# A tenth place for streamed expert weights: the rows' buffer B1 in the ring, places handed over in another order, and the last down weights ahead of the next block's first

### Which function is being tuned?

```python
# first block
x = x + concatenate([o_da, o_sb], -1) @ w_o          # both attentions, output projection
h2 = rms_norm(x, g_ffn)
pg = softmax(h2 @ wg + bg)                            # 4 groups, the best one is taken
p_top, e_loc = top_k(softmax(le of that group), 2)    # 2 of its 8 experts
y[e] = (silu(xs @ w1[e]) * (xs @ w3[e])) @ w2[e]      # 32 experts, rows sorted by expert
x = x + sum over a row's two experts of gate * y[e]
# second block
h_lat = modulate(rms_norm(x, g_pre), sh_m, sc_m); p_lat = h_lat @ w_in_2
h_ctx = modulate(rms_norm(ctx, g_pre), csh_m, csc_m); kv_a_c, kr_c = h_ctx @ w_in_2[:, KV_COL:]
...   # latent attention, Fourier mixing, w_out, gated feed-forward of width 2816
```

### Which lines change?

- **B1 as a place** (number NSLOT+4). It joins the line at I_EXP+9, sorted as freed after turn 3, and leaves it at item I_EXP+82. Its first item (I_EXP+13, part 3 of pair 2) waits for `ga_mm` 4 (the end of gather(1)) and `xn_out` 16. An extra pass, if there is one, first reads xn back from HBM into B1.
- **h2T in B1** instead of B3a, so the four activations that write xn now wait for `lg_mm` 1, the end of the logit products. One semaphore of the router's chain (`s0_set`) is dropped; its step uses the common one.
- **Output projection in another order**: quarters 2 and 3 of both halves first, then 0 and 1 of both, so B3b is read by the first four steps only. Slot 0 is used up at `wo_lo` 6 instead of 4, slot 4 at 8 as before. DVE makes all eight additions after its eighth split.
- **SP's order ahead of the experts**: I_EXP+8 after `da_max` 32, I_EXP+5 after `od_T` 4, I_EXP+6 after `wo_mm` 16, then +3 and +4, then +7 after `wo_mm` 32.
- **The end**: parts 2 and 3 of pair 30 are transferred ahead of i1. PE does both `down_pair` of pair 30 ahead of the context products, ACT and DVE follow in their orders.

```diff
-    WO = [(0, 2), (0, 3), (0, 0), (0, 1), (1, 0), (1, 1), (1, 2), (1, 3)]
+    WO = [(0, 2), (0, 3), (1, 2), (1, 3), (0, 0), (0, 1), (1, 0), (1, 1)]
-    h2T = B3[:, 0:4096].rearrange("p (c n) -> p c n", c=8)
+    h2T = B1[:, :].rearrange("p (c n) -> p c n", c=8)
...
-    use += [(NE - 4, 2), (NE - 4, 3), (None, None), (NE - 2, 2), (NE - 2, 3)]
+    use += [(NE - 4, 2), (NE - 4, 3), (NE - 2, 2), (NE - 2, 3), (None, None)]
...
+        if i == I_EXP + 9:
+            line_up.append(NSLOT + 4)
+            freed[NSLOT + 4] = 3.5
...
+        if i == LEAVE_B1:
+            line_up.remove(NSLOT + 4)
...
-            return wo_lo, 4 * (j - I_WO) + 4
+            return wo_lo, 2 * (j - I_WO) + 6
...
         load(I_EXP)
-        for i in range(I_EXP + 1, I_EXP + 5):
+        for i in (I_EXP + 1, I_EXP + 2):
+            e.wait_ge(*consumed(before[i]))
+            load(i)
+        e.wait_ge(da_max, 32)
+        load(I_EXP + 8)
+        e.wait_ge(od_T, 4)
+        load(I_EXP + 5)
+        e.wait_ge(wo_mm, 16)
+        load(I_EXP + 6)
+        for i in (I_EXP + 3, I_EXP + 4):
             e.wait_ge(*consumed(before[i]))
             load(i)
         e.wait_ge(wo_mm, 32)
-        load(I_EXP + 5)
-        load(I_EXP + 6)
         load(I_EXP + 7)
-        e.wait_ge(lg_mm, 1)
-        load(I_EXP + 8)
...
-            e.wait_ge(*consumed(before[i]))
+            if i == first_in_B1:
+                e.wait_ge(ga_mm, 4)
+                e.wait_ge(xn_out, 16)
+            else:
+                e.wait_ge(*consumed(before[i]))
             load(i)
...
# PE, the end of the experts
         e.wait_ge(cleared, 1)
+        p = NE // 2 - 1
+        e.wait_ge(cm_add, 4 * NE - 13)
+        down_pair(p, 0)
+        e.wait_ge(cm_add, 4 * NE - 10)
+        down_pair(p, 1)
         e.wait_ge(slot_in[where[i1]], landed[i1])
-        e.wait_ge(cm_add, 4 * NE - 14)
         acc(e, P[2][:, 0:256], ...).then_inc(cx_mm, 1)
...
-        p = NE // 2 - 1
         e.wait_ge(cm_add, 4 * NE - 8)
-        down_pair(p, 0)
+        combine_half(p, 0, (0, 1, 4, 5))
         e.wait_ge(cx_act, 1)
         mm(e, P[2][:, 256:512], ones, LW[:, 0:256], True, True).then_inc(cx_mm, 1)
         e.wait_ge(cx_dve, 1)
         mm(e, P[3][64:96, 0:256], fold, kraw_c, True, True).then_inc(cx_mm, 1)
-        down_pair(p, 1)
-        combine_half(p, 0, (0, 1, 4, 5))
         combine_half(p, 1, (0, 1, 4, 5))
...
# ACT
         e.wait_ge(h2_rs, 2)
+        e.wait_ge(lg_mm, 1)
         for k in range(4):
             e.activation(xn[:, k, :], X[:, k, :], ACT.Identity, scale=rs[:, k:k + 1]).then_inc(h2n, 1)
...
# DVE, the end of the experts
-        e.wait_ge(cx_mm, 2)
-        e.tensor_copy(kraw_c, P[3][:, 0:256]).then_inc(cx_dve, 1)
+        e.wait_ge(tail_mm, 8)
+        y_low(p, 0)
+        y_low(p, 1)
+        e.wait_ge(cx_mm, 1)
         for h in range(2):
             e.wait_ge(w1_hi, h + 1)
             minus(W1L[:, 4 * h:4 * h + 4, 0:384], ...).then_inc(w1_lo, 1)
-        e.wait_ge(tail_mm, 8)
-        y_low(p, 0)
+        e.wait_ge(cx_mm, 2)
+        e.tensor_copy(kraw_c, P[3][:, 0:256]).then_inc(cx_dve, 1)
+        added_half(p, 0, (0, 1, 4, 5))
+        e.wait_ge(cx_mm, 4)
+        e.tensor_copy(KR[:, 0:256], P[3][64:96, 0:256]).then_inc(cx_dve, 1)
+        added_half(p, 1, (0, 1, 4, 5))
         e.wait_ge(cx_act, 3)
         e.wait_ge(dn_half, p + 1)
         times(KVc, P[2][:, 0:256], kvg, LW[:, 256:512], ALU.mult).then_inc(cx_dve, 1)
-        e.wait_ge(cx_mm, 4)
-        e.tensor_copy(KR[:, 0:256], P[3][64:96, 0:256]).then_inc(cx_dve, 1)
-        y_low(p, 1)
-        added_half(p, 0, (0, 1, 4, 5))
-        added_half(p, 1, (0, 1, 4, 5))
```

More of the change, by code:

```diff
@@ L356, in body @@
     order = {item_of[u]: n for n, u in enumerate(turns)}
-    FIRST_SLOTS, LAST_SLOTS, LEAVE_TO = [NSLOT + 3, 1, 2, 0, 4, NSLOT + 2, NSLOT + 1, 3, NSLOT], {i1: NSLOT + 3, i1 + 1: 1, i1 + 2: 2, iw: 0, i0: 1}, I_EXP + 61
+    FIRST_SLOTS, LAST_SLOTS, LEAVE_TO, LEAVE_B1 = [NSLOT + 3, 1, 2, 0, 4, NSLOT + 2, NSLOT + 1, 3, NSLOT], {i1 - 2: 1, i1 - 1: 2, i1: NSLOT + 3, iw: 0, i0: 1}, I_EXP + 61, I_EXP + 82
     where, before, landed = [], [], []
-    line_up, count = [], [0] * (NSLOT + 4)
+    line_up, count = [], [0] * (NSLOT + 5)
     early = [0, 1, 2, 4, 1, 0, 4, 1, 2, 4, 1, 2, 1, 2, 0, 4, 1, 2, 0, 4]
@@ L366, in body @@
             line_up = FIRST_SLOTS
-        if I_EXP + 9 <= i < iw:
+        if i == I_EXP + 9:
+            line_up.append(NSLOT + 4)
+            freed[NSLOT + 4] = 3.5
+        if I_EXP + 9 <= i < i1:
             line_up.sort(key=freed.get)
@@ L384, in body @@
     last_in_TO = max(j for j in range(len(items)) if where[j] == NSLOT + 2)
+    first_in_B1 = where.index(NSLOT + 4)
     def slot_at(i, lo, hi):
         k = where[i]
-        return ring[:, k, lo:hi] if k < NSLOT else (B3[:, 0:4096], B3[:, 4096:8192], TO, MORE)[k - NSLOT][:, lo:hi]
+        return ring[:, k, lo:hi] if k < NSLOT else (B3[:, 0:4096], B3[:, 4096:8192], TO, MORE, B1)[k - NSLOT][:, lo:hi]
     def slot(i, n, cols, at=0):
@@ L399, in body @@
     WO2 = [slot(I_OUT + h, 8, 512) for h in range(2)]
-    slot_in = [sem(f"slot{k}_in") for k in range(NSLOT + 4)]
+    slot_in = [sem(f"slot{k}_in") for k in range(NSLOT + 5)]
     x_in = [sem(f"x{t}_in") for t in range(4)]
@@ L637, in pe_pass @@
         e.wait_ge(ov_dve, 1)
+        e.wait_ge(ov_wa, 32)
         for c in range(8):
@@ L844, in out_part @@
                 if n == 2:
-                    e.wait_ge(od_lo, 4)
-                if n == 4:
                     e.wait_ge(od_out, 4)
                     e.wait_ge(da_wt, 16)
+                if n == 4:
+                    e.wait_ge(od_lo, 4)
                 e.wait_ge(wo_lo, n + 1)
+            if n == 2 and k == 3:
+                e.wait_ge(od_lo, 4)
             for c in range(2):
@@ L852, in out_part @@
                 m = three(e, P[WO_BANKS[h][k]], rh[:, 2 * (u % 2) + c, q], rl[:, 2 * (u % 2) + c, q], hi[:, c, :], lo[:, c, :],
-                          n % 4 == 0 and c == 0, n % 4 == 3 and c == 1)
+                          u == 2 and c == 0, u == 1 and c == 1)
             m.then_inc(wo_mm, 1)
@@ L1676, in scalar @@
         e.wait_ge(ov_done, 1)
+        e.wait_ge(tail_mm, 8)
+        y_high(p, 0)
+        y_high(p, 1)
+        e.wait_ge(slot_in[where[i1]], landed[i1])
+        for h in range(2):
+            e.activation(W1H[:, 4 * h:4 * h + 4, :], W1[:, 4 * h:4 * h + 4, 0:384], ACT.Copy).then_inc(w1_hi, 1)
         e.wait_ge(cx_mm, 1)
@@ L1679, in scalar @@
         e.activation(LW[:, 0:256], P[2][:, 0:256], ACT.Square).then_inc(cx_act, 1)
-        e.wait_ge(slot_in[where[i1]], landed[i1])
-        for h in range(2):
-            e.activation(W1H[:, 4 * h:4 * h + 4, :], W1[:, 4 * h:4 * h + 4, 0:384], ACT.Copy).then_inc(w1_hi, 1)
-        e.wait_ge(tail_mm, 8)
-        y_high(p, 0)
         e.wait_ge(cx_mm, 3)
@@ L1688, in scalar @@
         rsqrt(LW[:, 256:512]).then_inc(cx_act, 1)
-        y_high(p, 1)
         for k in range(4):
```

19 lines of the change are left out of this document (9 added, 10 removed).

### What does the profiler show before the change?

One profiled execution on the slowest core, in us unless ns is written; L12 is line 12 of the kernel. 1 busy time (PEld: TensorE's weight loads), 2 busy tenths in 40 slices (PEclk: granted clock), 3 DMA queues, 4 the chain that ended last, 5 costly groups with the idle time before them and its releaser, 6 DMA issues.

```text
span 1433.7 us, 16158 instructions
## 1 busy us (share of the span) xinstructions
PE 1386.6 (97%) x6524; PEld 871.9 (61%) x6524; DVE 619.8 (43%) x1104; ACT 444.1 (31%) x755; POOL 59.3 (4%) x113
## 2 busy tenths in 40 slices
PE   6999999899999999999999999999999999999998
PEld 5777775576533333333333375655678888888886
DVE  5225555835434334433343465487353232233224
ACT  4124775623010010001200263386353222223232
POOL 0000110000210001001000001000000000000000
PEclk9999999899999999999999999999999999999999
DMA  8541117618899999999999923000053313313001
GB/s 350 219 170 59 59 60 294 264 59 333 320 424 425 424 423 424 424 428 425 421 424 427 374 74 147 1 1 1 0 235 117 118 59 117 117 59 118 30 0 59
DMA packets 32371, 304.07 MB, mean 212 GB/s; under 512 B 6315, under 2 KB 6315, under 8 KB 10536
## 3 DMA queue, kind: packets, MB, share of 16 engines
q1 hardware_dynamic: 29592, 298.69, 51.6%
q0 software_dynamic: 2272, 3.52, 0.7%
q10 hardware_dynamic: 432, 0.81, 0.2%
HBM read 302.59 MB, written 4.25 MB: 214 GB/s over the span
## 4 chain that ended last, share of the span: by engine, by line
PE 86%; DMA 8%; DVE 3%; ACT 2%; issue 1%; DVEq 0%; SPq 0%; POOL 0%; ACTq 0%
PE ps L58 81%; DMA ring<-in_w 7%; PE ps L1291 2%; PE ps L1011 1%; PE ps L967 1%; DMA MORE<-in_w_gu 1%; DMA X<-in_x 0%; PE ps L678 0%; PE ps L698 0%; PE ps L880 0%; ACT WH L1856 0%; PE ps L926 0%; ACT TO L1574 0%; DVE TMP L2190 0%; DVE TMP L1974 0%
## 5 line engine op out<-in xcount | busy, mean ns | idle before, releaser
L58 PE MATMUL ps<-ring,B 128*64 128x512 f32 (+3 forms) x624 | 146.8, 589 | 2.4 <-DMA ring<-in_w 1.2
L58 PE MATMUL ps<-XH,WH 128*128 128x512 f32 (+1 forms) x368 | 140.6, 382 | 1.3 <-DVE XL L1971 0.7
L58 PE MATMUL ps<-XL,WH 128*128 128x512 f32 (+1 forms) x368 | 139.8, 380 | 0.0
L58 PE MATMUL ps<-XH,WL 128*128 128x512 f32 (+1 forms) x368 | 139.7, 380 | 0.0
L1633 ACT ACTIVATE TMP<-ps 64x512 f32<-64x512 f32 x32 | 19.0, 594 | 302.7 <-PE ps L58 301.6
L58 PE MATMUL ps<-B 128*64 128x512 f32 (+5 forms) x408 | 110.2, 555 | 0.3 <-DMA B<-in_w 0.3
L2307 DVE TENSOR_TENSOR X<-ps,X 128x512 f32<-128x512 f32 x112 | 72.2, 686 | 63.7 <-PE ps L58 63.7
L58 PEld LDWEIGHTS ps<-ring,B 128*64 128x64 f32 (+1 forms) x624 | 43.7, 137 | 78.0 <-issue 73.8
L1856 ACT ACTIVATE WH<-ring 128x2048 fp32r<-128x2048 f32 x24 | 46.0, 1918 | 126.3 <-PE ps L58 126.3
L1971 DVE TENSOR_TENSOR WL<-ring,WH 128x2048 fp32r<-128x2048 f32 x24 | 55.0, 2292 | 66.2 <-ACT WH L1856 66.2
L58 PE MATMUL ps<-ring,TMP 128*64 128x512 f32 x336 | 75.3, 594 | 5.0 <-DMA ring<-in_w 5.0
(11 more groups left out here) (365 smaller groups left out, 2442.5 us busy)
## 6 DMA issues: line engine op xcount, KB each, us to landing
ring<-in_w SPq DMA_DIRECT2D x57, 2048.0 KB, 26.9
B<-in_w SPq DMA_DIRECT2D x21, 2048.0 KB, 27.8
ring<-in_w_ada SPq DMA_DIRECT2D x12, 2048.0 KB, 8.4
MORE<-in_w SPq DMA_DIRECT2D x11, 2048.0 KB, 25.4
ring<-in_w_gu SPq DMA_DIRECT2D x8, 2048.0 KB, 8.0
TO<-in_w SPq DMA_DIRECT2D x7, 2048.0 KB, 18.9
ring<-in_w_in SPq DMA_DIRECT2D x6, 2048.0 KB, 12.2
ring<-in_w_down SPq DMA_DIRECT2D x4, 2048.0 KB, 7.3
```

The lines of the kernel that those rows point to most:

```text
L58: return e.matmul(o, l, r, start=first, stop=last, skip_group_check=True)
```

### How long did it take before?

| | us |
|---|---|
| median of 3 runs | 1434.92 (1431.44 to 1435.66) |
| the profiled execution, its own time | 1435.44 |
| its span, first to last instruction | 1433.7 |
| PE busy | 1386.6 (97%) |
| DVE busy | 619.8 (43%) |
| ACT busy | 444.1 (31%) |
| transfers | 304.07 MB, 212 GB/s on average |

### Faster or slower?

The kernel needs nearly the same time, 0.16% more.

| | before | after |
|---|---|---|
| median | 1434.07 (1431.24 to 1435.66, 12 runs) | 1435.78 (1433.08 to 1438.15, 12 runs) |
| the profiled execution, its own time | 1435.44 | 1435.17 |
| its span | 1433.7 | 1433.4 |
| PE busy | 1386.6 | 1384.9 (97%) |

The ratio of the times is 1.0016, with a 95% interval from 1.0008 to 1.0023. That is +2.3 us (+1.1 to +3.3). The kernel became a little slower, by less than the 0.3% that I had called the bound of a difference. The two profiled executions are equal within 0.3 us, so the loss can't be read from their spans; it has to be found stage by stage.

The account below looks back on a forecast made before the run. The prediction took the experts to be bound by the stream's start plus bytes at 424 GB/s. Terms of -1.0 and +1.1 us summed to +0.1: 1435.5 us against the profiled execution, 1435.0 on the median, range 1430.5 to 1438.0.

Parts of the forecast that it names:

- The stream term: Expert weight transfers: B1's first item, issued earlier at 382.9, fills part of the 383 to 390 gap; -1.0 us (0 to -3.6).
- The hand-over term: End of the experts: PE waits for KVc behind all eight DVE additions; net +1.1 us, bounds 0 and +2.4.
- Terms of 0 us: Early loads, projection order, later xn, down weights ahead of i1, extra passes, dropped semaphore: each forecast at 0 us.
- (1): Start of the stream: the item in MORE is issued at about 364.3 again; otherwise the early steps moved PE.
- (2): Early experts: an issue into B1 at 382.9, and transfers above 338 GB/s from 383 to 390 us.
- (3): Experts: 424 GB/s up to 800 us, with PE's waits for weights at 6 to 8 us.
- (4): End of the stream: the last items take near 40 us from issue to landing.
- (5): Hand-over: PE waits about 2 us for DVE's line of KVc; turn_x starts within 1.5 us of 833.3.
- (6): Hand-over: the granted clock is 1.00 after 800 us.
- A: Experts: places were the limit, so PE's 8.0 us of weight waits vanish; -6.9 us, 1428.0 us; chance 0.13.
- B: Hand-over: the clock drops behind the new wait, adding 5.0 us to the sum, 1440.0 us; chance 0.07.
- C: Gap at 383 to 390: B1 does nothing, only the hand-over counts; +1.1, 1436.0 us; shares the forecast's chance, 0.80.

Follow-up runs that it names:

- kernel 10: The changed kernel with the old hand-over, B1's first item also waiting for up_half 3, as late as the item behind it; ratio 0.9998 to the kernel before.
- kernel 4: The changed kernel with three idle products of PE put before its wait for KVc; ratio 1.0014 to the kernel before.
- kernel 1: The kernel before with only the change's hand-over (item order and PE, ACT, DVE orders at the end); 1436.8 us, ratio 1.0023.
- kernel 7: The changed kernel with the old hand-over and without B1 in the line; ratio 1.0001 to the kernel before.
- kernel 8: The changed kernel with the old hand-over, wo_high(2) and wo_low(2) put ahead of od_high(3) and od_low(3); 1430.83 us, ratio 0.9981 to the kernel before.
- kernel 9: The kernel before with items I_EXP+48 and +49 (down weights of pair 14) only half transferred; ratio 0.9970 to the kernel before.
- kernel 6: The kernel before with TO leaving the line of places at item I_EXP+31 instead of +61; ratio 1.0000 to the kernel before.
- kernels 5: The kernel before with items I_EXP+12 and +13 (down weights of pair 2) only half transferred; ratio 0.9991 to the kernel before.
- kernel 2: The changed kernel with the old hand-over; 1432.68 us, ratio 0.9996 to the kernel before.
- 3: The changed kernel with KVc moved ahead of the last four additions on DVE; 1433.33 us, ratio 1.0002 to the kernel before.

### Why was the prediction right or wrong?

The total held, in part by luck. The forecast was 1435.0 and the median 1435.78, within the range, and the difference lies within 0.3%. But I had forecast a change of +0.1 us and it was +2.3, close to my upper bound of +2.4. The time came nearer than the change because the kernel before, 1434.92 in the three runs I had, has a median of 1434.07 in twelve. Of the two terms one was right in size and the other was not.

**The stream term, -1.0 us: right in size.** The runs with and without B1 differ by 1.3 in (b). What I took from the row at 383 to 390 us (a lost 1.4 us of transfer time, of which some can be filled) was the right row and about the right share. That the whole gain is the one shift of B1's first item was too simple: kernel 10 keeps more than half of it without that shift. The changed kernel's own trace shows -1.7, and some 0.4 of that is scatter.

**The hand-over term, +1.1 us: the step that failed.** It was +3.25, outside my own bound of 2.4. The wait was the right one: PE stands for KVc behind all eight additions. Two things were mis-sized.
- *The wait.* I let DVE start W1L at the half of the 5.16 us of context products. The first of the two context sums, for which DVE waits, ended 3.7 us after their start (816.59, then W1L at 820.35 behind 2.17 us of idleness). The trace of before had shown it: there the products start at 813.07, and ACT's square of the first sum starts 3.8 us later, released by PE (its line stands behind this list). The chain on DVE was right from there on, so that KVc was 1.0 us later than worked out, counted from the last down products of pair 28: 829.39 - 801.48 = 27.9, where I had 832.0 - 805.06 = 27.0. turn_x came 30.32 - 28.26 = 2.1 us later at full clock (kernel 4) instead of 1.2. Of these 0.35 were given back behind turn_x, where I had 0.1.
- *The clock.* My sum had no price for it. My bound of 2.4 us took the WKV products at 1.89 us; they took 3.50.

The line of the trace before that I should have gone by:

```profile
816.86 0.38 ACT L1679 ACTIVATE LW<-ps 128x256 f32<-128x256 f32 x1 [6.11 <-PE ps L58]
```

The sum with the measured terms is -1.3 + 3.25 = +1.95 us, and the ratio says +2.3 (+1.1 to +3.3). With kernel 1's hand-over (43.42, which is +4.67) it would be +3.4. So the two terms suffice, but not to the tenth of a us: how long the clock falls differs between executions.

**Terms of 0 us.** The early loads cost and bring nothing that can be measured (kernel 7, 1.0001). The projection's order kept its wait of 1.7 us, as worked out, and the "at best -1.7" was real: kernel 8 took it. Hence the upper end of what the change could have brought lay in an edit beside it.

**The checks of the prediction, one by one.**
(1) The item in MORE went out at 362.44, not at 364.3. By my text that would mean that the early steps moved PE. One trace each can't say that: kernel 1, which has the old steps, has 360.40. The start scatters with the clock from 262 to 287 us, as the last section tells.
(2) Right: B1's item was issued at 381.13, which is 382.9 less the 1.85 of the earlier start, and the stretch rose to 387 GB/s.
(3) Right: 424 GB/s, and 6.4 us of waits for weights.
(4) Wrong for the last items: 35.6 us from issue to landing again, not near 40. B1 leaves the line at item I_EXP+82, and the issue in question is of a later one. Ahead of that the growth by one item, which I had forecast, is there: 18.9 us at 400.3 (14.2 at 402.1 in the kernel before), 32.4 at 563.6 (27.8 at 562.0) and 41.3 at 700.4 (37.1 at 703.3).
(5) Right in the wait (2.72 us). turn_x at 833.34 looks like a hit, but only because all before it was 3.6 us earlier. I should have written this check as a distance.
(6) Wrong: 0.83 from 826 to 836.

**The rivals.** *A*, places as the limit (-6.9 us), is refuted for the stream after 390 us: bytes taken out bring their full time (kernel 9), a place less in the middle costs nothing (kernel 6), and with the tenth place PE's waits are still 6.4 us. The Trainium skill, Perfetto Trace Analysis, section Optimization Strategy, says that repeated gaps on the engine that should be full can mean too little SBUF for the next tile. PE's waits near 800 us are such gaps, and the changed kernel and kernel 9 show that they do not mean it here. The gap of the transfers at 383 to 390 us, which kernels 5 and 10 show, is one of places. *B*, the clock, was right in kind and wrong in size. It fell behind the new wait, for 3.4 us (after) and 6.8 us (kernel 1), not for 10, and cost 1.55 us in the one trace and some 3.0 in the other. I gave it no share of the sum because it "decides" only from 8.6 us on, as if the price were all or nothing; and my argument against it, a wait of 2.0 us with the clock at 1.00 on average in both stretches of the experts, rested on one trace. Behind that wait the clock did stay at 1.00, but behind others of its kind it fell, as the last section shows. *C*, that B1 does nothing, is 1.3 us from the traces and can't be told from them by times (kernel 2: -0.6 us, between -1.9 and +0.7).

### What carries over to other kernels?

Before a place is added for streamed data, read the time from issue to landing: where it was several times that of a single transfer and the rate was flat, only bytes counted here, and the place helped only in the stretch where the rate dipped. Where a small value that the full engine needs is made behind a queue of longer work on another engine, put it ahead of that queue; one such wait cost 1.7 us here by itself and 1.55 to 3.0 more because the clock fell behind it. And compare stages by distances between two events of the same trace, not by moments; a stretch with fixed ends showed 386 GB/s in a kernel that had nothing to show it for.

### What did the runs show of the hardware that I had not expected?

**The clock falls behind one short wait.** PE had been busy without a gap of over 0.4 us for 26 us when it stood for 2.72 us, and its next products ran at the lower level (1.2 instead of 2.4 GHz) for 3.4 us in one trace and for 6.8 us in another. With idle products in the same wait it stayed at 1.00.

It is not this wait alone. In all twelve traces PE stands for 1.86 us near 720 us, until DVE has written the context columns into TO (line 2341 of the kernel before). Behind it the clock fell for 3.4 us in kernels 4, 5, 6, 8 and 9 and not at all in the other seven, the kernel before among them. Kernel 4, then the kernel before:

```profile
721.00:727.00 6.00, 5.00 (x18) 1.83 (x20) 1.94 (x5) 0.00 (x0) 0.00 (x0) 0.72 1.02 425
```

```profile
724.00:730.00 6.00, 5.42 (x28) 2.15 (x30) 1.95 (x5) 0.00 (x0) 0.00 (x0) 1.00 1.01 419
```

Behind waits for weights near 700 us it fell after 3.31 us (kernel 1) and 2.20 us (kernel 7) and not after 2.00 (before), 2.06 (6) and 1.85 (10). What decides it for the same wait is not shown. There the fall cost nothing that (b) shows, since PE caught up and waited for weights again; in the hand-over PE sets the pace, and (c) grew by its whole price.

**The stage before scatters more than the change is worth.** From 262 to 287 us, where PE is busy some 20 of 25 us, the mean granted clock was 0.80 (before), 0.86 (after, 6), 0.93 (2, 3, 4, 7, 10) and 1.00 (1, 5, 9), and the item in MORE was issued at 364.3, at 362.4 and 363.2, at 362.8 to 363.3, and at 360.2 to 360.6. (Kernel 8, at 0.86, lacks the wait for UL and is left out.) Full clock goes with the earliest starts, but between 0.86 and 0.93 the order is not kept. The kernel before and kernels 1, 5, 6 and 9 do the same work up to there and lie between 360.2 and 364.3: 4 us between single executions, almost twice the change's effect. What decides the level in a given execution is not shown.
